# Norm of the last retention head in two column groups, and the residual's squares moved behind its normed halves, in an eight-core decoder step

## The diff under test

For the last head, centring, squares, root and scaling are done for the 192 prompt columns first, earlier in the list of steps, and for the four sample columns in steps of their own (`few_mean`, `few_var`, `few_mix`). The gates' Silu comes later, in step `gated`. The prompt columns are split for the `out` product in one piece in place of tile by tile. Ten filler matmuls (`WARM_MIX`) ahead of the last head's `out` are gone. ScalarE's squares of `x2` come behind all of `x2g`, and TensorE sums them one half pair of the FFN later.

```diff
-    steps += [("gate", h, 1), ("t2", h), ("gate", h, 2), ("gate", h, 3), ("t3", h), ("out", h - 1, 0), ("t4", h), ("out", h - 1, 1)]
-    steps += [("mean", h), ("gated", h), ("out", h - 1, 2), ("var", h), ("mix", h), ("out", h - 1, 3)]
+    steps += [("gate", h, 1), ("t2", h), ("mean", h), ("gate", h, 2), ("t3", h), ("var", h), ("gate", h, 3), ("t4", h), ("out", h - 1, 0)]
+    steps += [("few_mean", h), ("out", h - 1, 1), ("gated", h), ("few_var", h), ("mix", h), ("out", h - 1, 2), ("few_mix", h), ("out", h - 1, 3)]
...
-                for e in range(ET):
-                    act.wait_ge(mixed, h + e + 1)
-                    copy(mix_last[:, 0, e, :], o_t[:, e, :]).then_inc(mix_hi_done, 1)
+                copy(mix_last[:, 0, :, TD:NL], o_t[:, :, TD:NL]).then_inc(mix_hi_done, 1)
...
+                elif kind == "gated" and h == RH - 1:
+                    gates(h)
+                elif kind == "few_mean":
+                    squares(RH + 1, few_cols)
+                elif kind == "few_var":
+                    deviation(RH + 1, few_cols)
+                elif kind == "few_mix":
+                    act.wait_ge(mixed, RH + 1)
+                    copy(mix_last[:, 0, :, few_cols], o_t[:, :, few_cols]).then_inc(mix_hi_done, 1)
...
                             copy(x2g[:, 0, m, :], x2[:, m, :], scale=g_col(G_FFN0, m)).then_inc(x2g_hi_done, 1)
-                            square(0, m)
...
                 if p == 0:
                     split_before(N_MORE)
                     retention_over(act)
+                ahead(c)
+                if p == 1:
                     stat_root(0)
-                ahead(c)
                 if p:
                     hidden_act(p - 1)
                 ahead(c + 1)
+                if p == 0:
+                    for m in range(KT):
+                        square(0, m)
...
-                if h == RH - 1 and i == 0:
-                    pe.wait_ge(os_copied, RH)
-                    for _ in range(WARM_MIX):
-                        pe.matmul(halves(1, NL), xg[:, 0, 0, 0:P], xg[:, :, 0, 0:NL], start=True, stop=True)
...
-                        if i + m == 0 and (e == 0 or h == RH - 1):
-                            pe.wait_ge(mix_lo_done, h + e + 1)
+                        if i + m + e == 0:
+                            pe.wait_ge(mix_lo_done, h + 1 if h < RH - 1 else RH + 1)
...
-                    if p == 0 and half == 0:
+                    if p == 1 and half == 0:
                         squares(0)
...
                 tt(ab[:, p % 3, :, :], ab[:, p % 3, :, :], ps[:, b:b + 2, 0:NL], ALU.add).then_inc(pair_read, 1)
+                if p == 0:
+                    dve.wait_ge(stat_sqrt, 1)
+                    ch.link(V.reciprocal(rstd2[:, :], rstd2[:, :]))
```

More of the change, by code:

```diff
@@ L143 @@
 N_WARM, WARM_QUERIES, WARM_PAIR, WARM_TURN = 32, 12, 3, 5
-WARM_MIX, WARM_OUT = 10, 5
+WARM_OUT = 5
 BANK_SMALL = 4
@@ L272, in build @@
         gate_of = lambda h: gate_last if h == RH - 1 else gate_t
+        prompt_cols = lambda h: slice(TD, NL) if h == RH - 1 else slice(0, NL)
+        few_cols = slice(0, TD)
         mix_of = lambda h: mix_last if h == RH - 1 else mix
@@ L720, in mix_first, with gates, squares, deviation @@
                     return
-                for e in range(ET):
-                    act.wait_ge(mixed, h + e + 1)
-                    copy(mix_last[:, 0, e, :], o_t[:, e, :]).then_inc(mix_hi_done, 1)
+                copy(mix_last[:, 0, :, TD:NL], o_t[:, :, TD:NL]).then_inc(mix_hi_done, 1)
+            def gates(h):
+                act.wait_ge(gate_pre, ET * (h + 1))
+                gate = gate_of(h)
+                S.activation(gate[:, :, :], gate[:, :, :], ACT.Silu).then_inc(gate_act, 1)
+            def squares(n, cols):
+                act.wait_ge(centred, n)
+                S.activation(o_sq[:, :, cols], o_t[:, :, cols], ACT.Square).then_inc(osq_done, 1)
+            def deviation(n, cols):
+                act.wait_ge(var_mm, n)
+                S.activation(o_rstd[:, cols], ps[:, BANK_SMALL, NL + cols.start:NL + cols.stop], ACT.Sqrt, bias=eps).then_inc(var_sqrt, 1)
             def square(r, m):
@@ L767, in _ @@
                 elif kind == "mean":
[L768 to L772, removed]
-                elif kind == "var":
-                    act.wait_ge(var_mm, h + 1)
-                    S.activation(o_rstd[:, :], ps[:, BANK_SMALL, NL:2 * NL], ACT.Sqrt, bias=eps).then_inc(var_sqrt, 1)
+                    if h < RH - 1:
+                        gates(h)
+                    squares(h + 1, prompt_cols(h))
+                elif kind == "var":
+                    deviation(h + 1, prompt_cols(h))
+                elif kind == "gated" and h == RH - 1:
+                    gates(h)
+                elif kind == "few_mean":
[5 more added lines that the diff above has]
+                    copy(mix_last[:, 0, :, few_cols], o_t[:, :, few_cols]).then_inc(mix_hi_done, 1)
                 elif kind == "mix":
@@ L1126, in sample_outputs @@
                 pe.wait_ge(t1_done, h + 1)
+                if h == RH - 1:
+                    pe.wait_ge(var_sqrt, RH)
                 for e in range(ET):
@@ L1129, in sample_outputs, with column_mean, few_mean, few_variance @@
                 last.then_inc(t4_mm, 1)
-            def column_mean(h, at, done, tiles):
-                srcs = [o_sum[:, 0, :]] if h < RH - 1 else [tiles[:, e, :] for e in range(ET)]
+            def column_mean(at, done, srcs, cols):
                 for i, src in enumerate(srcs):
-                    last = pe.matmul(ps[:, BANK_SMALL, at:at + NL], mean_of, src, start=(i == 0), stop=(i == len(srcs) - 1))
+                    last = pe.matmul(ps[:, BANK_SMALL, at + cols.start:at + cols.stop], mean_of, src[:, cols], start=(i == 0), stop=(i == len(srcs) - 1))
                 last.then_inc(done, 1)
+            parts = lambda tiles: [tiles[:, e, :] for e in range(ET)]
             def mean(h):
-                pe.wait_ge(*((osum_done, h + 1) if h < RH - 1 else (os_done, h + 1)))
-                column_mean(h, 0, mean_mm, o_t)
+                if h < RH - 1:
+                    pe.wait_ge(osum_done, h + 1)
+                else:
+                    pe.wait_ge(t1_done, RH)
+                    pe.wait_ge(o_done, ET * RH)
+                column_mean(0, mean_mm, [o_sum[:, 0, :]] if h < RH - 1 else parts(o_t), prompt_cols(h))
             def variance(h):
                 pe.wait_ge(*((sqsum_done, h + 1) if h < RH - 1 else (osq_done, h + 1)))
-                column_mean(h, NL, var_mm, o_sq)
+                column_mean(NL, var_mm, [o_sum[:, 0, :]] if h < RH - 1 else parts(o_sq), prompt_cols(h))
+            def few_mean(h):
+                pe.wait_ge(os_done, h + 1)
+                column_mean(0, mean_mm, parts(o_t), few_cols)
+            def few_variance(h):
+                pe.wait_ge(osq_done, RH + 1)
+                column_mean(NL, var_mm, parts(o_sq), few_cols)
             def out(h, i):
@@ L1171, in _ @@
             do = {"q": queries, "k": keys, "gate": gate, "scores": scores, "t1": sample_scores, "u": weighted, "o": values,
-                  "t2": sample_values, "t3": sample_rows, "t4": sample_outputs, "mean": mean, "var": variance, "out": out}
+                  "t2": sample_values, "t3": sample_rows, "t4": sample_outputs, "mean": mean, "var": variance,
+                  "few_mean": few_mean, "few_var": few_variance, "out": out}
             pe.wait_ge(ones_set, 1)
@@ L1176, in _ @@
             for step in STEPS:
-                if step[0] not in ("norm", "gated", "mix"):
+                if step[0] not in ("norm", "gated", "mix", "few_mix"):
                     do[step[0]](*step[1:])
@@ L1662, in out_tile, with centre, inverse, normed @@
                 tt(x_loc[:, m, :], x_loc[:, m, :], src[:, 1, :], ALU.add).then_inc(out_read, 1)
+            def centre(n, cols):
+                dve.wait_ge(mean_mm, n)
+                tt(o_t[:, :, cols], o_t[:, :, cols], over(ps[:, BANK_SMALL, cols], ET), ALU.subtract).then_inc(centred, 1)
+            def inverse(n, cols):
+                dve.wait_ge(var_sqrt, n)
+                ch.link(V.reciprocal(o_rstd[:, cols], o_rstd[:, cols]))
+            def normed(cols):
+                return tt(o_t[:, :, cols], o_t[:, :, cols], over(o_rstd[:, cols], ET), ALU.mult)
+            def last_second(n, cols):
+                dve.wait_ge(mix_hi_done, n)
+                tt(mix_last[:, 1, :, cols], o_t[:, :, cols], mix_last[:, 0, :, cols].bitcast(F32), ALU.subtract).then_inc(mix_lo_done, 1)
             for step in STEPS:
@@ L1706, in _ @@
                 elif kind == "mean":
-                    dve.wait_ge(mean_mm, h + 1)
-                    tt(o_t[:, :, :], o_t[:, :, :], over(ps[:, BANK_SMALL, 0:NL], ET), ALU.subtract).then_inc(centred, 1)
+                    centre(h + 1, prompt_cols(h))
+                elif kind == "few_mean":
+                    centre(RH + 1, few_cols)
                 elif kind == "gated":
@@ L1711, in _ @@
```

(25 more changed lines are left out.)

## The computation

```python
def _retention_layer(x, pos, s0, ln, w_in, w_out, chunk):
    ...
    o, s_fin = _retention(q, k, v, s0, chunk)
    mu = jnp.mean(o, axis=-1, keepdims=True)
    var = jnp.mean(jnp.square(o - mu), axis=-1, keepdims=True)
    o = ((o - mu) * lax.rsqrt(var + EPS)).reshape(B, L, dv).astype(x.dtype)
    return (jax.nn.silu(gate) * o) @ w_out, s_fin

def _swiglu(x, ln, w_in, w_out):
    h = _rms(x, ln) @ w_in
    a, b = h[..., :D_FF], h[..., D_FF:]
    return (jax.nn.silu(a) * b) @ w_out
```

## Where the time went without the edit

| what | before |
|---|---|
| median of 3 runs | 614.5 us (614.44 to 614.96) |
| profiled execution, its own time | 614.44 us |
| span of the profile (slowest core) | 612.8 us (cores 609.0 to 612.8) |
| busy: PE, DVE, ACT, POOL | 586.4, 371.0, 281.9, 132.6 us |
| granted TensorE clock, slowest core | 0.983 |
| chain of waits, by engine | PE 74%, DVE 8%, DMA 7%, issue 5%, ACT 4% |

### Its profile

The page is one execution under the profiler, slowest core; times in us unless marked ns, Lnnn a source line. Parts: engine busy times, 40 slices in busy tenths (PEclk is TensorE's granted clock), DMA queues, the critical chain, the costliest instruction groups (busy, mean ns, idle before and its releaser), DMA issues.

```text
span 612.8 us, 12450 instructions; the slowest of 8 cores (609.0 to 612.8 us)
## 1 busy us (share of the span) xinstructions
PE 586.4 (96%) x4366; PEld 505.2 (82%) x4366; DVE 371.0 (61%) x593; ACT 281.9 (46%) x483; POOL 132.6 (22%) x142
## 2 busy tenths in 40 slices
PE   6879999999999999999899999999999889999998
PEld 6879998989989998999899999999997754443433
DVE  3558755686767686677979877767688821010100
ACT  4536134533544265555767766655567361200100
POOL 0053130501231023111434554450102100000000
PEclk8969999999999999999989999999999999999999
DMA  7994317452745455075699997773777699899970
GB/s 199 300 271 129 112 35 216 145 174 60 206 166 155 114 168 158 20 213 167 176 311 339 327 317 224 241 221 118 260 209 240 175 319 337 256 329 338 318 242 19
DMA packets 36820, 127.48 MB, mean 208 GB/s; under 512 B 4273, under 2 KB 6358, under 8 KB 36760
## 3 DMA queue, kind: packets, MB, share of 16 engines
q1 hardware_dynamic: 33072, 117.22, 61.6%
q0 software_dynamic: 2320, 8.36, 4.6%
q10 hardware_dynamic: 1368, 1.12, 0.7%
HBM read 123.90 MB, written 3.03 MB: 207 GB/s over the span
## 4 chain that ended last, share of the span: by engine, by line
PE 74%; DVE 8%; DMA 7%; issue 5%; ACT 4%; POOL 1%; SPq 0%; DVEq 0%; ACTq 0%; POOLq 0%
PE ps L994 22%; PE ps L995 12%; PE ps L1452 6%; PE ps L1357 4%; PE ps L1465 4%; DMA w_raw<-in_wr 3%; PE ps L987 3%; PE ps L989 3%; PE ps L988 3%; PE ps L996 3%; DMA row_raw<-in_xrow 2%; PE ps L1028 2%; PE ps L1029 2%; PE ps L1363 2%; DVE w_lo L1493 2%
## 5 line engine op out<-in xcount | busy, mean ns | idle before, releaser
L1493 DVE TENSOR_TENSOR w_lo<-w_raw,w_hi 128x1024 fp32r<-128x1024 f32 x73 | 93.7, 1286 | 28.5 <-ACT w_hi L640 28.3
L640 ACT ACTIVATE w_hi<-w_raw 128x1024 fp32r<-128x1024 f32 x74 | 77.6, 1053 | 35.1 <-PE ps L1029 12.7
L994 PE MATMUL ps<-x2g,hi 128*128 128x392 f32 x182 | 54.3, 360 | 0.0
L995 PE MATMUL ps<-x2g,lo 128*128 128x196 f32 x208 | 48.8, 255 | 0.0
L1493 DVE TENSOR_TENSOR lo<-raw,hi 128x1024 fp32r<-128x1024 f32 x34 | 41.2, 1221 | 5.7 <-ACT hi L640 5.2
L994 PE MATMUL ps<-x2g,w_hi 128*128 128x392 f32 x126 | 39.0, 370 | 0.8 <-DVE x2g L1497 0.8
L995 PEld LDWEIGHTS ps<-x2g,lo 128*128 128x128 f32 x208 | 39.3, 190 | 0.0
L1028 PE MATMUL ps<-xg,w_hi 128*128 128x256 f32 x128 | 35.9, 299 | 2.3 <-DVE w_lo L1493 2.3
L987 PE MATMUL ps<-S_hi,xr_hi 128*128 128x192 f32 (+1 forms) x128 | 36.6, 286 | 0.6 <-DVE S_lo L1493 0.5
L988 PE MATMUL ps<-S_lo,xr_hi 128*128 128x192 f32 (+1 forms) x128 | 36.2, 283 | 0.0
L989 PE MATMUL ps<-S_hi,xr_lo 128*128 128x192 f32 (+1 forms) x128 | 36.2, 283 | 0.0
(11 more groups left out here) (407 smaller groups left out, 1682.9 us busy)
## 6 DMA issues: line engine op xcount, KB each, us to landing
raw<-in_w SPq DMA_DIRECT2D x75, 512.0 KB, 7.2
w_raw<-in_wr SPq DMA_DIRECT2D x64, 512.0 KB, 4.5
w_raw<-in_w SPq DMA_DIRECT2D x33, 512.0 KB, 5.4
late_hi<-in_w SPq DMA_DIRECT2D x22, 512.0 KB, 13.5
late_lo<-in_w SPq DMA_DIRECT2D x22, 512.0 KB, 14.5
row_raw<-in_xrow SPq DMA_DIRECT2D x4, 512.0 KB, 11.3
s<-in_state POOLq DMA_DIRECT2D x4, 512.0 KB, 6.3
out_st_s<-s POOLq DMA_DIRECT2D x4, 512.0 KB, 5.5
```

The lines of the kernel that those rows point to most:

```text
L640: copy = lambda out, src, **kw: S.activation(out, src, ACT.Copy, **kw)
L994: pe.matmul(out, w[0], x, start=first, stop=False)
L995: done = pe.matmul(out[:, 0, :], w[1], x[:, 0, :], start=False, stop=False)
L1493: tt = lambda out, a, b, op: V.tensor_tensor(out, a, b, op)
```

## On the chip

The edit cost 0.71% of the run time.

The changed kernel takes 618.92 us (median of 4 runs, 618.35 to 619.5) against 614.73 us for the kernel before: ratio 1.0071, 95% interval 1.0054 to 1.0088. It is 4.2 us slower. The prediction was 616.0 us with a range of 612.7 to 618.2. Some executions, of every kernel, run with the cores of one die or of both at a lower clock and take longer; all times, medians and ratios here leave them out.

The account below looks back on a forecast made before the run. The prediction took TensorE to bound the kernel, waiting only about 5 us from 312 us to the end. It summed 614.5 + 0.9 (last head's norm) + 0.6 (second clock drop) = 616.0 us, range 612.7 to 618.2.

Parts of the forecast that it names:

- The last head's norm loses 0.9 us: Last head's norm and `out`: VectorE's added work brings the second output bank at about 293.2 us in place of 292.27.
- The forecast had the mix late, at about 291.5 us: Last head's norm: walking VectorE's and ScalarE's queues in order puts the mix for `out` ready near 291.5 us.
- the cost that the sum had at 1.5 us: Last head's norm on TensorE: sixteen small matmuls on four columns take about 1.5 us off a possible 3.4 us win.
- The squares start near 305.7 us: Residual's squares: they start near 305.7 us, and seven adds of 0.7 to 1.2 us each end near 311.6.
- TensorE waits 1.5 us for the sum: Sum of squares: the adds end near 311.6 us where TensorE wants them at 310, so it waits 1.5 us.
- It waits as much again for the chunk that is split behind the reciprocal: FFN after the sum: TensorE waits another 1.5 us for a chunk VectorE splits only behind the root's reciprocal.
- The old wait for the sum, the half clock behind it and the waits for x2g, the scaled residual, cost about 4 us, and the change gives that back: Residual's sum of squares: these cost about 4 us before; the new waits there use up the 4 us regained.
- A second clock drop adds 0.6 us: Behind the new waits at the sum of squares: a second clock drop may add some 0.6 us.
- The smaller waits for x2g go: Before the sum of squares: the waits for x2g were counted in the about 4 us that the change regains.
- the squares' part, forecast at 0.6 us: Second place, the residual's squares: new waits offset the 4 us regained, leaving some 0.6 us for a second clock drop.

## Afterwards

### Why the prediction was wrong

**The main cause of the loss** is the move of the residual's squares, ScalarE's work and TensorE's sum of it. With this move alone in the kernel before, it took 619.43 us against 615.03 (ratio 1.0068, 1.0045 to 1.0091); with the new norm of the last head alone, 615.0 (ratio 1.0004, 0.9992 to 1.0016). The change as a whole has 1.0071: within these intervals no interaction of the two parts shows.

**How the squares cost the time.** In the changed kernel the eight squares stand on ScalarE behind the split of the FFN's fourth weight chunk, and on the slowest core that split waited 2.52 us for the chunk's DMA, while the last tile of the residual had been in place since 301.3 us. The first square ran at 306.87 us. From it on, everything is one chain: squares and seven adds of 0.80 us (6.5 us in all), the sum on TensorE, the root, a reciprocal of 1.38 us, the scaling, and the fifth chunk's split behind it on VectorE. That this chain sets the time shows in the cores: the first square starts anywhere between 301.0 and 306.9 us, TensorE's wait for the sum is between 2.0 and 5.6 us, and from the first square to the first matmul of the FFN's second part it is 106.3 to 106.5 us on all eight. The Trainium skill, "TensorE: Matmul & The Clock Gate", section "Architectural detail: the array is 16× 32×32, not 1× 128×128", says that ScalarE's and VectorE's queues are strictly first in, first out; the trace agrees: the eight squares, whose inputs were ready, ran only behind the late split.

**How much is which.** With the squares put ahead of the fourth chunk's split the kernel took 617.08 us (ratio 1.0037, 1.0024 to 1.0049, against 1.0071 for the change). So squares that queue behind the late chunk are about half of the loss. The other half is best explained by the later sum, with the root and the reciprocal behind it, ahead of the fifth chunk's split. The stretch from the last `out` product to the FFN's second part (median of the cores 107.8 us before, 111.1 in the change) is 109.3 us with the squares put ahead, where TensorE still waits 1.2 to 2.1 us for the sum; and it is 109.1 us with the later sum alone, the squares at their old places, where it waits for the sum not at all but 1.7 us for the fifth chunk. This half rests on these records, as there is no valid time for the later sum alone. With the next three chunks also split ahead of the root that wait is gone, and the kernel still took 615.9 us against 614.7 (ratio 1.0027, 1.0012 to 1.0041). Why the fourth chunk lands late on some cores and not on others is open.

Point by point:

- *The last head's norm loses 0.9 us.* Not shown, and the steps to it were off: with the norm's change alone the loss is 0.0 us by the medians and 0.2 by the ratio, with an interval from 0.5 us won to 1.0 us lost. Counted from the same step of the last head on the slowest cores, TensorE reached the second output bank 0.2 us later than before and not 0.9. The forecast had the mix late, at about 291.5 us; on the same scale it was ready at about 290.9, just before TensorE came. The waits for banks came, 0.36 and 0.81 us. They took a part of the gain of the missing filler (2.0 us and 0.4 us of idle behind it) and of the matmuls no longer spread out (the last head's `out` took 11.8 us before and 10.7 after), and so did the cost that the sum had at 1.5 us: two groups of column means of four columns, 1.00 and 0.95 us. The rest was not taken apart.
- *The squares start near 305.7 us.* This is the step that failed. It took the fourth chunk as landed: in the trace of before ScalarE never waited for it, as it came to that split only at 308.28 us, behind the root. In the change it comes there at 303.4 us on the slowest core, and on five of eight cores the chunk was not yet there. Counted from the last `out` matmul the first square was forecast at about 3.2 us; it came at 3.2 us on the three cores without a wait, and at 4.7 to 7.2 us on the others. The metric is the slowest core.
- *TensorE waits 1.5 us for the sum.* It was 2.0 us on the cores without a late chunk and up to 5.6 us on the others.
- *It waits as much again for the chunk that is split behind the reciprocal.* The mechanism is real, but the waits do not add up: at full clock it was 1.70 us, behind twenty filler matmuls; in the changed kernel, at half clock, 0.21 us.
- *The old wait for the sum, the half clock behind it and the waits for x2g, the scaled residual, cost about 4 us, and the change gives that back.* This term was too large. The wait was 1.06 us, the two waits for x2g 0.77 and 0.25, and the half clock 1.2 us (107.8 us against 106.6 between cores of the kernel before with and without it): 3.3 us. Of this 0.6 us did not come back, as the old wait had covered another, for the FFN's second chunk. So even on the three cores where the first square came as forecast the stretch was 109.6 us, 1.8 more than the median of before, where the forecast had 0.6.
- *A second clock drop adds 0.6 us.* The drop came (granted clock 0.50, which is 1.2 GHz, from about 311 to 317 us on the slowest core), and cost about 0.4 us: with twenty filler matmuls ahead of the wait, and the clock at 1.00 on the slowest core, the kernel took 619.3 us (ratio 1.0078) and not less, as TensorE only ran sooner into the same chain.
- *The smaller waits for x2g go.* Right: in place of 0.77 and 0.25 us there is none, and with the norm's change alone they stayed (0.8 and 0.3 us), so it is the squares' move that removed them.

The direction was right, the size was not: 1.5 us forecast, 4.2 us measured. The 0.9 us for the norm did not show; the squares' part, forecast at 0.6 us, measured 4.2 us by its ratio.

### What to carry to other kernels

Work that is moved "behind" something in an in-order queue waits for everything that stands before it there, also for a DMA that no one waited for in the old trace: look when that item would be reached under the new order and when its data lands, on all cores. When you take a wait away, look for what it covered: here 0.6 of its 1.06 us came back as a wait for a weight chunk. When a reduction feeds a normalization, its start sets the end; take it off the place where it hides only if the chain behind it (adds, sum, root, reciprocal, next splits) has slack of its own. And before filling an idle stretch of TensorE to hold its clock, ask what it waits for next: if that is the same chain, full clock buys a longer wait.

### What the runs showed of the hardware

- Matmuls of four columns are not cheap: eight of them took 0.95 to 1.00 us, eight of 192 columns from the same line 1.46 us.
- The landing of one chunk, asked for in the same way by the same code on eight cores, held ScalarE not at all on three cores and for 0.2 to 3.6 us on the others; the DMA engines were busy for all of that stretch (share 1.02 from 302 to 306 us and 1.00 from 306 to 312 us on the slowest core).
- The price of the same half clock depends on what TensorE does next: behind the old wait for the sum it cost 1.2 us, between cores of one execution; behind the new, longer wait about 0.4 us.
- The clock can drop in a kernel's old code: behind the old filler the granted clock went to 0.50 on 6 of the 22 cores read in the three experiments that keep it, and on none of 8 in the record of the kernel before. In the 32 records of kernels with the new norm it never did. That is a count, not a cause.
